# One model kernel on Trainium2: two small orders around weight splitting, the place of a latent normalization, and one more low-part pass on GpSimd

## The edit

Four things are moved.

- `low_of` gives GpSimd the pieces of index 2, 5, 8, 11 and now 14 of the sixteen, in each of the orders that use it (output of A, output of B, output of C, merged activations).
- In both PLE steps the split of the block after next at the first `ple_w` block is made in the second half, as for every other block, rather than in the first half after `rstd` (ScalarE) and after "gate scaled" (VectorE).
- In stage B the normalization of the key latent stands ahead of all `z` evictions on VectorE and ScalarE, rather than behind the first two `z` blocks; the temporaries are listed in that order, and the split of the third `z` block stands ahead of that normalization on ScalarE.
- In stage B GpSimd makes the low part of that third `z` block between the two halves of the rope keys, rather than behind both.

```diff
--- before.py
+++ after.py
@@ -704,7 +704,7 @@
         og_order = [(k, hf) for k in range(6) for hf in range(2)] + [(6, 0), (7, 0), (6, 1), (7, 1)]
 
         def low_of(order, k, hf):
-            return "ul_po" if order.index((k, hf)) in (2, 5, 8, 11) else "ul"
+            return "ul_po" if order.index((k, hf)) % 3 == 2 else "ul"
 
         need_og = lambda k, hf: [("uh", "O", k, hf), (low_of(og_order, k, hf), "O", k, hf)]
 
@@ -1137,7 +1137,7 @@
                 on.wait_ge(dv, "p_hi", j, 0)
                 dv.tensor_tensor(Pl[:, 0, :], praw[0][:, :], Ph[:, 0, :], ALU.subtract).then_inc(*on.up(dv, "p_lo", j, 0))
                 for nm, n, i, hf, done, prev in steps:
-                    if hf and i != PLE[0]:
+                    if hf:
                         w_lo(dv, i + 2)
                     if done:
                         if is_last(n, hf):
@@ -1148,8 +1148,6 @@
                         on.wait_ge(dv, "rstd", st, hf)
                         on.wait_ge(dv, *before)
                         dv.tensor_tensor(t, ps[:, bank[GATE[n], hf], :], RA[:, half(hf)], ALU.mult).then_inc(*on.up(dv, "gate scaled", j, n, hf))
-                        if (i, hf) == (PLE[0], 0):
-                            w_lo(dv, i + 2)
                         on.wait_ge(dv, "gate", j, n, hf)
                         on.wait_ge(dv, "mm", PLE[n], hf)
                         dv.tensor_tensor(t, ps[:, bank[PLE[n], hf], :], t, ALU.mult).then_inc(*on.up(dv, "gated", j, n, hf))
@@ -1213,13 +1211,11 @@
                     on.wait_ge(ac, f"p{k}", j)
                     ac.activation(Ph[:, k, :], praw[k][:, :], ACT.Copy).then_inc(*on.up(ac, "p_hi", j, k))
                 for nm, n, i, hf, done, prev in steps:
-                    if hf and i != PLE[0] and not (done and is_last(n, hf)):
+                    if hf and not (done and is_last(n, hf)):
                         w_hi(i + 2)
                     if done:
                         if (n, hf) in firsts:
                             rstd(st, hf, tbank[hf], RA, T)
-                        if (i, hf) == (PLE[0], 0):
-                            w_hi(i + 2)
                         if is_last(n, hf):
                             read_on_scalar(*prev)
                         t = T_["gate", n, hf][0]
@@ -1318,9 +1314,8 @@
             T_sq = tmps([((w, k, hf), ("acc", w, k, hf)) for w, k, _, hf in first if k])
             T_q = tmps([((k, hf), ("cq_lo" if k < 2 else "cq_lo_po", k, hf)) for hf in range(2) for k in range(3)])
             T_r = tmps([((w, hf), e) for hf in range(2) for w, e in (("x", ("rope", "k", hf, 1)), ("a", ("roped", "k", hf, 2)), ("b", ("roped", "k", hf, 0)))])
-            T_z = tmps([((n, hf), ("z", "B", n, hf)) for n in Z_ORDER[:2] for hf in range(2)])
             T_k = tmps([((k, hf), ("ck_lo", k, hf)) for hf in range(2) for k in range(2)])
-            T_z.update(tmps([((n, hf), ("z", "B", n, hf)) for n in Z_ORDER[2:] for hf in range(2)]))
+            T_z = tmps([((n, hf), ("z", "B", n, hf)) for n in Z_ORDER for hf in range(2)])
             every = tuple(range(8))
 
             def tensor():
@@ -1364,9 +1359,8 @@
                     on.wait_ge(dv, *before)
                     dv.tensor_tensor(x, ps[:, bank[LR, hf], :], RB[:, half(hf)], ALU.mult).then_inc(*on.up(dv, "kr", hf))
                     rope_vector(x, ktab[:, half(hf)], T_r["a", hf][0], T_r["b", hf][0], [("kr", hf), T_r["a", hf][1], T_r["b", hf][1]], ("k", hf))
+                normed("k", CK, T_k, "bkn")
                 for n, i in zip(Z_ORDER, Z):
-                    if n == Z_ORDER[2]:
-                        normed("k", CK, T_k, "bkn")
                     for hf in range(2):
                         to, before = T_z[n, hf]
                         on.wait_ge(dv, "mm", i, hf)
@@ -1414,14 +1408,13 @@
                         on.wait_ge(ac, "hd", 7)
                     ac.activation(to, cqr[:, 3 * (w == "k") + k, half(hf)], ACT.Square).then_inc(*on.up(ac, "sq", w, k, hf))
                 normed_hi("q", CQ, T_q, LR + 2)
+                normed_hi("k", CK, T_k, Z[0] + 2)
                 for n, i in zip(Z_ORDER, Z):
-                    if n == Z_ORDER[2]:
-                        normed_hi("k", CK, T_k, Z[1] + 2)
                     for hf in range(2):
-                        if hf and i != Z[1]:
+                        if hf and i != Z[0]:
                             w_hi(i + 2)
                         on.wait_ge(ac, "zs", "B", n, hf)
-                        if n == 0 and hf == 0:
+                        if n == Z_ORDER[0] and hf == 0:
                             for k in range(2):
                                 on.wait_ge(ac, "ck_lo", k, 1)
                             on.wait_ge(ac, "cq_lo_po", 2, 1)
@@ -1439,13 +1432,15 @@
                     on.wait_ge(po, "cq_hi", 2, hf)
                     po.tensor_tensor(CQ[1][:, 2, half(hf)], T_q[2, hf][0], CQ[0][:, 2, half(hf)], ALU.subtract).then_inc(*on.up(po, "cq_lo_po", 2, hf))
                 for hf in range(2):
+                    if hf:
+                        w_lo(po, Z[0] + 2)
                     k0 = [t[64:96, half(hf)] for t in Ks[0]]
                     rope_gpsimd(T_r["a", hf][0], T_r["b", hf][0], *k0, ("k", hf))
                     on.wait_ge(po, "roped", "k", hf, 2)
                     for x in range(2):
                         po.tensor_copy(Ks[1][x][64:96, half(hf)], k0[x]).then_inc(*on.up(po, "roped", "k2", hf, x))
                     on.settled(po)
-                for i in Z:
+                for i in Z[1:]:
                     w_lo(po, i + 2)
                 on.ends(po, "end B", "po")
 
```

## The program it belongs to

```python
def mla(u, w_in, q_norm, w_qb, kv_norm, w_kvb, w_out):          # layer B
    proj = u @ w_in
    cq, ckv, k_rope, z = jnp.split(proj, [Q_LORA, Q_LORA + KV_LORA, Q_LORA + KV_LORA + B_ROPE], axis=-1)
    q = (rms_norm(cq, q_norm) @ w_qb)...
    kv = (rms_norm(ckv, kv_norm) @ w_kvb)...
    ...
    return (o * jax.nn.silu(z)) @ w_out

def first_block(x, p, ...):
    h = x
    for i in range(DEPTH):                                       # DEPTH = 2: A, then B
        u = rms_norm(h, norm_g[i])
        ...
        h = h + y
        gate = jax.nn.sigmoid(rms_norm(h, ple_norm_g[i]) @ ple_w_gate[i])
        h = h + (p[i] @ ple_w[i]) * gate
    return rms_norm(h, final_norm_g)

def second_block(x, c, ...):                                     # layer C
    ...
    merged = g_ssm * jnp.einsum("bse,ed->bsd", y_ssm, w_proj_ssm) + g_att * jnp.einsum("bse,ed->bsd", y_att, w_proj_att)
    x = x + gate[:, None, :] * jnp.einsum("bsd,de->bse", merged, w_out)
    return _rmsnorm(x, final_norm_w)
```

## The kernel as it stood

| | |
|---|---|
| time, median of 3 runs | 2909.65 us (2905.88 to 2911.72) |
| the profiled execution: time, span | 2911.72 us, 2910.4 us |
| TensorE (PE) busy | 2783.5 us, 96% of the span |
| VectorE (DVE) busy | 1590.3 us, 55% |
| ScalarE (ACT) busy | 1358.3 us, 47% |
| GpSimd (POOL) busy | 846.4 us, 29% |
| chain that ended last | PE 85%, DVE 6%, ACT 4%, issue 3%, POOL 1% |

### Its profile

One profiled execution on the slowest core, in us unless ns is written; L12 is line 12 of the kernel. 1 busy time (PEld: TensorE's weight loads), 2 busy tenths in 40 slices (PEclk: granted clock), 3 DMA queues, 4 the chain that ended last, 5 costly groups with the idle time before them and its releaser, 6 DMA issues.

```text
span 2910.4 us, 36297 instructions
## 1 busy us (share of the span) xinstructions
PE 2783.5 (96%) x13800; PEld 2274.9 (78%) x13800; DVE 1590.3 (55%) x2770; ACT 1358.3 (47%) x2487; POOL 846.4 (29%) x664
## 2 busy tenths in 40 slices
PE   8999999999899999999997999999999999999997
PEld 6778777777788888887774877778787888887875
DVE  5667784643388888887467755531002444333034
ACT  5657864334366666674435334441113334333122
POOL 0334431223345455542121212133221111112331
PEclk9999999999999999999998999999999999999998
DMA  3101131221000000003110200132211010101232
GB/s 131 40 30 41 41 131 56 99 70 44 26 10 10 10 10 10 17 23 145 48 55 28 104 27 23 30 101 87 58 51 37 30 30 30 30 30 44 73 116 72
DMA packets 54443, 148.77 MB, mean 51 GB/s; under 512 B 6144, under 2 KB 14976, under 8 KB 54272
## 3 DMA queue, kind: packets, MB, share of 16 engines
q1 hardware_dynamic: 54272, 146.46, 15.4%
HBM read 129.66 MB, written 16.78 MB: 50 GB/s over the span
## 4 chain that ended last, share of the span: by engine, by line
PE 85%; DVE 6%; ACT 4%; issue 3%; POOL 1%; DMA 0%; SPq 0%; ACTq 0%; DVEq 0%; POOLq 0%
PE ps L327 79%; PE ps L445 4%; PE ps L2616 1%; ACT t L311 1%; PE ps L768 1%; DVE t L1670 1%; ACT t L807 0%; DVE t L898 0%; DVE t L2962 0%; POOL t L318 0%; DVE t L867 0%; DVE t L1683 0%; DMA t<-in_xT 0%; DVE t L1972 0%; DVE t L1787 0%
## 5 line engine op out<-in xcount | busy, mean ns | idle before, releaser
L327 PE MATMUL ps<-t,t 128*128 128x512 f32 (+5 forms) x11912 | 2620.2, 379 | 99.0 <-ACT t L2061 9.5
L327 PEld LDWEIGHTS ps<-t,t 128*128 128x128 f32 (+2 forms) x11912 | 2073.5, 185 | 574.8 <-issue 115.5
L318 POOL TENSOR_TENSOR t<-t,t 128x1024 fp32r<-128x1024 f32 (+2 forms) x169 | 359.9, 2130 | 1269.8 <-ACT t L311 1269.3
L311 ACT ACTIVATE t<-t 128x1024 fp32r<-128x1024 f32 (+2 forms) x205 | 187.0, 913 | 668.1 <-PE ps L327 667.2
L1726 POOL TENSOR_SCALAR t<-t,t 128x1024 f32<-128x1024 f32 x128 | 145.7, 1138 | 182.8 <-DVE t L1676 179.8
L1670 DVE TENSOR_TENSOR t<-ps,t 128x512 fp32r<-128x512 f32 x256 | 164.2, 681 | 15.7 <-ACT t L1587 13.8
L445 PE MATMUL ps<-t,t 128*128 128x128 f32 x1176 | 160.5, 274 | 12.8 <-DVE t L1670 7.6
L445 PEld LDWEIGHTS ps<-t,t 128*128 128x128 f32 x1176 | 131.8, 141 | 36.8 <-issue 24.9
L1683 DVE TENSOR_REDUCE t<-ps 128x1 f32<-128x1024 f32 x128 | 154.0, 1203 | 1.8 <-PE ps L327 1.8
L1587 ACT ACTIVATE t<-ps 128x512 fp32r<-128x512 f32 x256 | 140.1, 591 | 11.3 <-PE ps L445 7.2
L1595 ACT ACTIVATE t<-ps,t 128x1024 f32<-128x1024 f32 x128 | 142.9, 1117 | 1.9 <-DVE t L1683 1.5
(11 more groups left out here) (219 smaller groups left out, 2420.5 us busy)
## 6 DMA issues: line engine op xcount, KB each, us to landing
t<-in_wflat SPq DMA_DIRECT2D x156, 512.0 KB, 3.6
t<-in_wada SPq DMA_DIRECT2D x48, 256.0 KB, 4.1
t<-in_xT SPq DMA_DIRECT2D x16, 512.0 KB, 7.5
t<-in_wflat SPq DMA_DIRECT2D x32, 128.0 KB, 2.1
hd<-t SPq DMA_DIRECT2D x8, 512.0 KB, 3.0
t<-hd SPq DMA_DIRECT2D x8, 512.0 KB, 6.5
x2d<-t SPq DMA_DIRECT2D x8, 512.0 KB, 6.9
md<-t SPq DMA_DIRECT2D x16, 256.0 KB, 4.4
```

The source lines that it names most:

```text
L311: ac.activation(parts(i)[0][:, 0:n], raw[i % 2][:, 0:n], ACT.Copy).then_inc(*on.up(ac, "whi", i))
L318: e.tensor_tensor(lo[:, 0:n], raw[i % 2][:, 0:n], hi[:, 0:n], ALU.subtract) \
L327: return pe.matmul(o, l, r, start=start, stop=stop)
```

## A guess before measuring

The prediction took TensorE to bound the kernel. PLE steps +4.0, merge +2.0 and stage B -0.6 us summed to +5.4 us, or 2915.0 us, with a range of 2909.5 to 2919.5 us.

## Measured

The kernel now needs 0.51% more time.

The changed kernel takes 2922.74 us (median of 4 runs, 2921.4 to 2924.74) against 2907.77 us before (4 runs, 2905.85 to 2911.72): 1.0051 of the time before, with a 95% interval of 1.0038 to 1.0064. It is slower by some 15 us, where 5.4 us was forecast. The profiled execution took 2922.75 us, with a span of 2921.4 us, 11.0 us above the span before. The profiled execution of before was the slowest of its four, 4.0 us above their median, so the two traces show 11.0 of the 15 us.

A forecast was written before the change was run, and what follows sets the result against it.

The forecast's parts named there:

- What bounds the kernel: Whole kernel: TensorE bounds it, busy 96% of the span; a move counts only where its next operand is just in time or late.
- PLE steps: Second gate block in both PLE steps: its split behind table load and sigmoid makes TensorE wait 2.0 us more each, +4.0 us.
- Stage B, third block: Third z block in stage B: its split is ready at about 691, so TensorE's 1.84 us wait goes, -1.8 us.
- Stage B, fourth block: Fourth z block in stage B: behind the key normalization, ready near 707 where TensorE wants it at about 705.8, +1.2 us.
- The sign of stage B: Stage B as a whole: the third z block's gain and the fourth's loss together give a small gain, -0.6 us.
- Merge: End of the merge: low part of piece (7, 0) goes to GpSimd behind an add, ready near 2805.4, +2.0 us.

## Afterwards

### Why the prediction missed the size and had the direction of its sum right

The measured 2922.74 us lies above the forecast 2915.0 us and above the upper end of its range, 2919.5 us. The main cause of the measured 15 us (1.0051 of the time before) is that three operands on which TensorE waits became late or later: the second gate block in both PLE steps, the fourth z block in stage B, and one activation piece at the end of the merge. With only the split in the two PLE steps moved the kernel took 1.0028 of the time before, with only the changes to stage B 1.0019, with only the fifth low part given to GpSimd 1.0007, which can't be told from nothing by itself (0.9998 to 1.0016). Together that is 0.54%, against the 0.51% of all three.

- **What bounds the kernel.** The prediction held that TensorE bounds it and that only operands which are just in time or late count. Right: TensorE is busy 2786.5 us after and 2783.5 us before. With each matmul set against its twin, the two executions drift apart by 1 us or more only at the places that the prediction named, in the first loads and weights up to the first PLE step (-2.0 us in all), and at three waits that both kernels have and behind which the clock was low in only one of them (+1.5, -1.6 and +1.3 us).
- **PLE steps, forecast +4.0 us.** The forecast let the split stand behind a table load and a sigmoid on ScalarE, for 2.0 us in each of the two steps, with nothing later to give it back. The mechanism was right, and nearly all of the loss stayed (0.5 us was taken up by a short wait near 516 us that the kernel before has). The term was mis-sized: TensorE waits 2.8 us in each step. The prediction took the subtraction of VectorE at its old length of 1.23 us; behind the wait for the gate it starts together with GpSimd's add and takes 2.17 us. With only ScalarE's pass moved it took 1.23 us and the wait was 1.86 us. The Trainium skill, "SBUF — State Buffer", section "SBUF: two separate sides", states that a VectorE operation with two SBUF inputs and a GpSimd operation that reads SBUF exclude each other for a whole instruction; the trace agrees, since the subtraction ended 1.09 us after the end of the add, about its own 1.23 us. Slow matmuls behind the wait added 1.4 us in the first step and none in the second.
- **Stage B, third block, forecast -1.8 us.** Its wait went away as forecast, but the gain was 3.6 us. The prediction left out that in the kernel before eight matmuls behind this wait ran at a granted clock of 0.52, which cost 1.7 us more.
- **Stage B, fourth block, forecast +1.2 us.** This is the step that failed worst: the loss was 6.8 us. The forecast had the key normalization end at 701 us, the block ready near 707 us and TensorE want it at 705.8 us. With the shift of this part of the kernel (1.9 us) taken off, TensorE wanted it at 705.8 us, as forecast, but the normalization ended at 703.6 us and the block was ready near 710.1 us, so the wait was 4.4 us. The passes of the normalization had been taken at their old length. Its first pass took 2.78 us beside GpSimd's low part, and 0.75 us with that low part moved away; the split then started 1.5 us sooner. For what stands between the end of the normalization and the ready block (a table load, three Silu passes and the split itself) the forecast had 6 us, and it took 6.5 us. Behind the wait eleven matmuls ran slow (granted clock 0.74 from 707 to 720 us), another 2.3 us. When ScalarE made this block's high part between the halves of the normalization instead, TensorE had no wait and no slow matmuls here, and the span fell by 6.1 us, to 2915.3, although the first pass still took 2.77 us.
- **The sign of stage B.** The prediction had -0.6 us for the whole stage; with the changes to stage B alone the kernel was 3 to 8 us slower. A late operand was exchanged for one that is later.
- **Merge, forecast +2.0 us.** The forecast was that one piece's low part, given to GpSimd, comes behind an add there and holds up the last projection. Right: the wait at the start of the last projection rose from 2.9 to 4.8 us. Its sum was loose: the end of the add at 2804.26 us and a pass of 1.3 us make 2805.6 us, or +2.3 us, not 2805.4. In the trace only 1.1 us of it stayed, since fewer matmuls ran slow behind the longer wait (10, where 14 had).
- **The lower clock.** It stood in no term of the sum. In the changed kernel matmuls ran slow behind the wait in the first PLE step (granted clock 0.60 from 502 to 506 us), behind the one in stage B and at the start of attention B (0.76). The Trainium skill, "TensorE: Matmul & The Clock Gate", section "What's actually happening", states that TensorE has two levels, 1.2 GHz when idle and 2.4 GHz when busy; the trace agrees with two levels, with matmuls of 393 ns shortly ahead of the 1.84 us wait in the kernel before and of 628 ns right behind it.
- **What stays open.** The 1.5 us at the start of attention B follow a wait of 2.1 us that both kernels have, with full clock behind it before (1.00) and not after (0.76). The same wait was followed by slow matmuls with the changes to stage B alone, and by none in the changed kernel with GpSimd's low part of the third z block put back behind the rope keys. Why the clock falls behind one such wait and not behind another wasn't settled, so part of the 15 us hangs on it.

### What to carry to other kernels

When a split or load for the next block is moved behind other work, follow it to the moment at which the bottleneck engine wants it, and do the same for the block after it: taking one operand out of its lateness can put the next one there. Lengths of passes may be taken from the old profile only where the same engines are idle or busy beside them; look for a GpSimd pass that will now start together with a VectorE pass. A new wait of TensorE should be priced with the slow matmuls that may follow it: behind waits of 1.84 to 4.42 us they cost from nothing to 2.3 us here.

### What the runs showed of the hardware that was not expected

- A VectorE subtraction of 128x1024 took 1.23 us alone and 2.17 us when it started 0.18 us behind a GpSimd add of 128x512; a scalar_tensor_tensor of 128x512 took 0.75 us alone and 2.78 us beside a GpSimd subtraction of 128x1024.
- Behind waits of 1.84 and 4.42 us matmuls of 128x512 took 628 ns (median) in place of 393 ns, eight and eleven of them. The length of the wait alone does not decide it: behind a wait of 3.33 us in stage B, with GpSimd's low part of the third z block behind the rope keys, 21 matmuls had a median of 398 ns; behind a wait of 2.8 us matmuls ran slow in the first PLE step of the changed kernel and not in the same step with only the PLE split moved (granted clock 1.00 from 502 to 516 us).
